# Moving a decoder block's transposes from TensorE to DMA transposes

**Profile.** How to read it: one execution, slowest core, us unless ns; L and a number is a source line. 1 busy time by engine, 2 the same in 40 slices (tenths; PEclk the granted TensorE clock), 3 DMA queues, 4 the chain that set the end, 5 groups by cost and what they waited for, 6 DMA issues and landing times.

```text
span 3260.5 us, 50561 instructions; the slowest of 8 cores (3250.2 to 3260.5 us)
## 1 busy us (share of the span) xinstructions
PE 3083.2 (95%) x16384; PEld 1489.9 (46%) x16384; DVE 1810.7 (56%) x3654; ACT 1015.7 (31%) x1584; POOL 577.3 (18%) x868
## 2 busy tenths in 40 slices
PE   3888999999999999999999999999999999999997
PEld 1343444444444444444444444444444444444453
DVE  3155465564647546465564646556475464646645
ACT  1222333323333332332323323332333323323331
POOL 1012022130201202012130211303012130211302
PEclk9989999999999999999999999999999999999999
DMA  7998444544435444444544445444354544445433
GB/s 178 213 226 224 169 149 155 188 170 157 163 141 188 174 166 161 154 165 155 188 168 148 171 142 189 169 156 175 139 180 155 176 168 160 156 152 184 166 117 120
DMA packets 98752, 544.46 MB, mean 167 GB/s; under 512 B 11074, under 2 KB 19266, under 8 KB 46148
## 3 DMA queue, kind: packets, MB, share of 16 engines
q1 hardware_dynamic: 76324, 477.74, 41.2%
q0 software_dynamic: 22176, 63.48, 9.0%
HBM read 512.37 MB, written 58.72 MB: 175 GB/s over the span
## 4 chain that ended last, share of the span: by engine, by line
PE 75%; DVE 9%; issue 6%; DMA 6%; POOL 3%; ACT 1%; DVEq 0%; SPq 0%; POOLq 0%; ACTq 0%
PE bank L343 39%; PE bank L335 15%; PE bank L414 6%; PE bank L437 5%; PE bank L349 3%; DMA ring<-wall 2%; DVE Hp L677 2%; DMA Xr<-x 2%; POOL Xr L934 1%; DVE Fp L673 1%; PE bank L479 1%; PE bank L477 1%; DVE F L824 1%; DVE Fp L674 1%; DMA Fp<-x 1%
## 5 line engine op out<-in xcount | busy, mean ns | idle before, releaser
L335 PE MATMUL bank<-ring,hT 128*128 128x512 bf16 x4096 | 929.0, 388 | 31.5 <-DVE Fp L674 23.7
L343 PE MATMUL bank<-hT,ring 128*128 128x512 bf16 x4096 | 899.8, 380 | 7.8 <-DMA ring<-wall 7.8
L335 PEld LDWEIGHTS bank<-ring,hT 128*128 128x128 bf16 x4096 | 405.2, 100 | 546.2 <-issue 99.2
L343 PEld LDWEIGHTS bank<-hT,ring 128*128 128x128 bf16 x4096 | 398.6, 98 | 479.7 <-issue 12.7
L542 ACT ACTIVATE junk<-Xr 128x1024 bf16<-128x1024 f32 x128 | 134.9, 1054 | 581.7 <-DVE Xr L804 499.3
L973 POOL TENSOR_TENSOR st_rs<-st_rs,mh 128x4 f32<-128x4 f32 x64 | 64.8, 1012 | 1267.9 <-DVE st_rs L747 1267.9
L717 DVE TENSOR_TENSOR Bp<-bank,cpk 128x512 bf16<-128x512 f32 x64 | 42.4, 683 | 432.4 <-PE bank L359 432.4
L343 PE MATMUL bank<-retT,ring 128*128 128x512 bf16 x1024 | 237.5, 380 | 21.9 <-ACT retT L579 21.9
L414 PE MATMUL bank<-ring,mergedT 128*128 128x512 bf16 x1024 | 231.8, 382 | 22.2 <-DVE mergedT L796 16.2
L437 PE MATMUL bank<-ring,h1T 128*128 128x512 bf16 x1024 | 243.3, 381 | 0.0
L343 PE MATMUL bank<-gu,ring 128*128 128x512 bf16 x1024 | 238.4, 381 | 2.4 <-DMA ring<-wall 2.4
(11 more groups left out here) (85 smaller groups left out, 3403.2 us busy)
## 6 DMA issues: line engine op xcount, KB each, us to landing
ring<-wsc SPq DMA_DIRECT2D x360, 1024.0 KB, 6.3
Fp<-x SPq DMA_DIRECT2D x64, 512.0 KB, 11.9
Xr<-x SPq DMA_DIRECT2D x64, 512.0 KB, 9.2
out<-Xr POOLq DMA_DIRECT2D x64, 512.0 KB, 5.0
ring<-wall POOLq DMA_DIRECT2D x24, 1024.0 KB, 19.5
wsc<-ring SPq DMA_DIRECT2D x24, 1024.0 KB, 17.8
cs<-cstab SPq DMA_DIRECT2D x16, 384.0 KB, 9.2
pb<-p POOLq DMA_DIRECT2D x64, 64.0 KB, 3.8
```

The lines of the kernel that those rows point to most:

```text
L335: ins = h.matmul(o, lhsT=hv[:, kt, chunk(c)], rhs=w[:, kt, :], start=(kt == 0), stop=(kt == 7))
L343: ins = h.matmul(o, lhsT=w[:, kt, chunk(m)], rhs=src[:, kt, :], start=(kt == 0), stop=(kt == 7))
```

**Timings so far.**

- time, median of runs: 3263.02 us
- profiled execution: its time / span of its slowest core: 3262.07 / 3260.5 us
- spans of the eight cores: 3250.2 to 3260.5 us
- granted TensorE clock, mean: 0.98
- TensorE matmul busy: 3083.2 us, 95% of the span
- VectorE / ScalarE / GpSimd busy: 1810.7 (56%) / 1015.7 (31%) / 577.3 us (18%)
- TensorE transposes of Hp tiles (2048 of 128x128): 147.5 us busy
- data moved by the DMA queues: 544.46 MB, mean 167 GB/s
- SyncE's queue, share of the 16 DMA engines: 41.2%

**Computes.**

```python
h = rms_norm(x, g_mixer)
q, k, v, ret_gate, su, sv, sgu_gate, merge_ret, merge_sgu = split(h @ w_in)      # 8192 columns
q, k = rotary(q), rotary(k)                                                      # 4 heads of 128
ret = unit_norm(retention(q, k, v)) * silu(ret_gate)      # chunkwise, with a state carried from chunk to chunk
sgu = gelu(su) * (ws_causal @ unit_norm(gelu(sv)) + bs) * silu(sgu_gate)
merged = sigmoid(merge_ret) * (ret @ w_ret_out) + sigmoid(merge_sgu) * (sgu @ w_sgu_out)
x = x + merged @ w_out
x = x + sigmoid(rms_norm(x, g_ple) @ w_ple_gate) * (p @ w_ple_proj)              # p: 256 wide
out = rms_norm(x, g_final)
```

**Patch.** The transposes on TensorE, their PSUM groups and the copies out of PSUM are gone. SyncE issues a DMA transpose for each chunk (`turn_h`, `turn_qk`, `turn_ret`, `turn_x1`: 128x1024 bf16, SBUF to SBUF, 16 in a stage) on the queue that carries its loads, at the places shown in its program. The gains are now multiplied in SBUF by VectorE after the transpose has landed (`h_gain`, `x1_gain`), and qxT is made from qkT. Hp has one fixed slot per chunk for the four tiles in turn, so a write into it waits for the transpose that reads the tile before. p is laid out turned by the host and loaded once a stage. The output projection runs spatial column blocks 4 to 7 first, then retention and spatial blocks in alternation, then retention blocks 0 to 3; the ring blocks of the two branches change places to match. VectorE gates the retention part in its PSUM bank instead of in an F2 slot.

```diff
-OR_ORDER = (6, 7, 0, 1, 2, 3)
+OUTP = (("s", 4), ("s", 5), ("s", 6), ("s", 7), ("r", 4), ("s", 0), ("r", 5), ("s", 1), ("r", 6), ("s", 2), ("r", 7),
+        ("s", 3), ("r", 0), ("r", 1), ("r", 2), ("r", 3))
 
 def v3(ap, a, b):
...
-            def transposes(name, src, n):
-                pb = claim(*name).bitcast(BF16)
-                for k in range(n):
-                    ins = h.transpose(out=pb[:, chunk(k)], in_=src[:, chunk(k)], identity=ident[:])
-                done(ins, *name)
-
-            def a_tr(s, c):
-                h.wait_ge(a_h, 4 * s + c + 1)
-                transposes(("at", s, c), hp_h(s, c), 8)
             def ret_s(s, c):
                 o = claim("rs", s, c)
...
                     h.wait_ge(*slot_in(s, b))
                 if dt == 4:
                     for c in range(NCH):
-                        h.wait_ge(*evac("rt", s, c))
+                        h.wait_ge(tr_r[c], 16 * (s + 1))
                 projT(("or", s, dt), retT, b, dt % 4)
             def d_st(s, c):
...
                     w = blk(B_WO + hf)
                     if c == 0:
                         h.wait_ge(*slot_in(s, B_WO + hf))
-                        h.wait_ge(merged_done, 8 * s + 8)
+                        for dt in range(8):
+                            h.wait_ge(*evac("or", s, dt))
                     o = claim("d", s, c, hf)
                     for kt in range(8):
                         ins = h.matmul(o, lhsT=mergedT[:, kt, chunk(c)], rhs=w[:, kt, :], start=(kt == 0), stop=(kt == 7))
                     done(ins, "d", s, c, hf)
-            def d_tr(s, c):
-                h.wait_ge(*evac("d", s, c, 0))
-                h.wait_ge(*evac("d", s, c, 1))
-                transposes(("dt", s, c), hp_x1(s, c), 8)
-                i = 4 * s + c
-                h.wait_ge(p_in[i % 3], 16 * (i // 3 + 1))
-                transposes(("pt", s, c), Pb[:, i % 3], 2)
-
...
                     for k2 in range(2):
-                        ins = h.matmul(o, lhsT=pt[:, k2, :], rhs=wpp[:, k2, half(hf)], start=(k2 == 0), stop=(k2 == 1))
+                        ins = h.matmul(o, lhsT=PT[:, k2, chunk(c)], rhs=wpp[:, k2, half(hf)], start=(k2 == 0), stop=(k2 == 1))
                     done(ins, "ep", s, c, hf)
-            h.wait_ge(id_in, 16)
-            for c in range(NCH):
-                a_tr(0, c)
             for s in range(nst):
-                nxt = s + 1 < nst
                 hv = hTv(s)
                 for c in range(NCH):
-                    h.wait_ge(*evac("at", s, c))
+                    h.wait_ge(hT_done, c + 1 if s == 0 else 4 + 8 * s)
                     for j in range(2):
                         proj(("qk", s, c, j), s, c, B_Q + j)
                 for c in range(NCH):
...
-                for c in range(NCH):
-                    h.wait_ge(rope_done, 4 * s + c + 1)
-                    transposes(("qt", s, c), hp_rot(s, c), 8)
                 if s == 0:
                     h.wait_ge(const_pool, 2)
                     h.wait_ge(const_dve, 6)
...
-                    h.wait_ge(*evac("qt", s, c))
+                    h.wait_ge(qx_done, 4 * s + c + 1)
...
                 for dt in range(8):
                     h.wait_ge(*evac("mix", s, dt))
-                outp_s(s, 4)
-                outp_s(s, 5)
-                outp_s(s, 6)
-                ret_t(s, NCH - 1)
-                outp_r(s, 4)
-                outp_r(s, 5)
-                for i, dt in enumerate(OR_ORDER):
-                    if dt != 6:
+                for br, dt in OUTP:
+                    if br == "s":
                         outp_s(s, dt)
-                    outp_r(s, dt)
-                    if nxt and i in (1, 3, 5):
-                        a_tr(s + 1, i // 2)
-                if nxt:
-                    a_tr(s + 1, 3)
-                d_st(s, 0)
-                d_st(s, 1)
-                d_tr(s, 0)
-                d_st(s, 2)
-                d_tr(s, 1)
-                d_st(s, 3)
-                d_tr(s, 2)
-                e_st(s, 0)
-                d_tr(s, 3)
-                e_st(s, 1)
-                e_st(s, 2)
-                e_st(s, 3)
+                    else:
+                        outp_r(s, dt)
+                for c in range(NCH):
+                    d_st(s, c)
+                for c in range(NCH):
+                    e_st(s, c)
 
         @block.scalar
...
                 h.wait_ge(a_rstd, 4 * s + c + 1)
                 if s > 0:
-
-                    h.wait_ge(*full("rt", s - 1, 3))
-                h.activation(out=hp_h(s, c), in_=Fp[:, c], func=AF.Copy, scale=st_a[:, c, 1:2]).then_inc(a_h, 1)
+                    h.wait_ge(tr_r[c], 16 * s)
+                h.activation(out=Hp[:, c], in_=Fp[:, c], func=AF.Copy, scale=st_a[:, c, 1:2]).then_inc(a_h, 1)
             def est(s, c):
                 h.wait_ge(d_rstd, 4 * s + c + 1)
...
-            def a_tr(s, c):
-                k, _ = U[("at", s, c)]
-                h.wait_ge(*full("at", s, c))
-                if s >= 2 and c == 0:
-                    h.wait_ge(*full("mg", s - 2, 1, 7))
-                h.tensor_tensor(out=hTv(s)[:, :, chunk(c)], in0=v3(bank[k][:].bitcast(BF16), 8, 128),
-                                in1=GMIX.unsqueeze(2).to_broadcast([128, 8, 128]), op=ALU.mult).then_inc(bank_evac[k], 1)
+            def h_gain0(c):
+
+                hv = hTv(0)[:, :, chunk(c)]
+                h.wait_ge(tr_h[c], 16)
+                h.tensor_tensor(out=hv, in0=hv, in1=GMIX.unsqueeze(2).to_broadcast([128, 8, 128]), op=ALU.mult).then_inc(hT_done, 1)
+
+            def h_gain(s):
+                for c in range(NCH):
+                    h.wait_ge(tr_h[c], 16 * (s + 1))
+                for kt in range(8):
+                    h.tensor_scalar(out=hTv(s)[:, kt, :], in0=hTv(s)[:, kt, :], scalar1=GMIX[:, kt:kt + 1], scalar2=None,
+                                    op0=ALU.mult).then_inc(hT_done, 1)
             def qk(s, c):
                 t4 = cs4(s)
...
+                if s > 0:
+                    h.wait_ge(tr_x[c], 16 * s)
+                h.tensor_tensor(out=Hp[:, c], in0=Fp[:, (2 * c) % 4], in1=Fp[:, (2 * c + 1) % 4], op=ALU.add).then_inc(rope_done, 1)
+
+            def qx(s, c):
+                if c == 0 and s > 0:
+                    h.wait_ge(*full("rr", s - 1, 3, 1))
+                h.wait_ge(tr_q[c], 16 * (s + 1))
+                h.tensor_tensor(out=qxT[:, :, chunk(c)], in0=qkT[:, 0:4, chunk(c)], in1=XIm, op=ALU.mult).then_inc(qx_done, 1)
             def sv(s, c):
                 i = 4 * s + c
...
-            def or_(s, i, dt):
+                h.tensor_tensor(out=F2[:, i], in0=bank[k][:], in1=sig, op=ALU.mult).then_inc(bank_evac[k], 1)
+
+            def or_(s, dt):
+
                 k, _ = U[("or", s, dt)]
                 sig = sigl[:, dt, :] if dt < 4 else mergedT[:, dt - 4, :]
-                a_, b_ = f2_slot(s, "a", dt), F2[:, f2[("b", dt)][0]]
+                n = 8 * s + retention.index(dt) + 1
                 h.wait_ge(*evac("mg", s, 0, dt))
                 h.wait_ge(*full("or", s, dt))
-                h.tensor_tensor(out=a_, in0=bank[k][:], in1=sig, op=ALU.mult).then_inc(bank_evac[k], 1)
-                h.wait_ge(*evac("or", s, dt))
-                h.tensor_tensor(out=mergedT[:, dt, :], in0=a_, in1=b_, op=ALU.add).then_inc(merged_done, 1)
+                h.tensor_tensor(out=bank[k][:], in0=bank[k][:], in1=sig, op=ALU.mult).then_inc(gated_r, 1)
+                h.wait_ge(gated_r, n)
+                h.wait_ge(*evac("os", s, dt))
+                h.tensor_tensor(out=mergedT[:, dt, :], in0=bank[k][:], in1=F2[:, f2[dt][0]], op=ALU.add).then_inc(bank_evac[k], 1)
             def dst(s, c):
                 h.wait_ge(xr_in[c], 16 * (s + 1))
+                if s + 1 < nst:
+                    h.wait_ge(tr_h[c], 16 * (s + 2))
+                else:
+                    h.wait_ge(tr_r[c], 16 * (s + 1))
                 for hf in range(2):
                     k, _ = U[("d", s, c, hf)]
                     h.wait_ge(*full("d", s, c, hf))
-                    h.tensor_tensor(out=hp_x1(s, c)[:, half(hf)], in0=bank[k][:], in1=Xr[:, c, half(hf)], op=ALU.add)
+                    h.tensor_tensor(out=Hp[:, c, half(hf)], in0=bank[k][:], in1=Xr[:, c, half(hf)], op=ALU.add)
                     h.tensor_tensor(out=Xr[:, c, half(hf)], in0=bank[k][:], in1=Xr[:, c, half(hf)], op=ALU.add).then_inc(bank_evac[k], 1)
-            def d_tr(s, c):
+            def x1_gain(s, c):
                 i = 4 * s + c
-                k, _ = U[("dt", s, c)]
-                h.wait_ge(*full("dt", s, c))
-                if i >= 3:
-                    h.wait_ge(*full("ep", (i - 3) // 4, (i - 3) % 4, 1))
-                h.tensor_tensor(out=v3(H1T[:, i % 3], 8, 128), in0=v3(bank[k][:].bitcast(BF16), 8, 128),
-                                in1=GPLE.unsqueeze(2).to_broadcast([128, 8, 128]), op=ALU.mult).then_inc(bank_evac[k], 1)
-                k, _ = U[("pt", s, c)]
-                h.wait_ge(*full("pt", s, c))
```

(207 more changed lines are left out.)

50 lines of the change are left out of this document (10 added, 40 removed).

**Outcome.** Change in run time: +6.9%.

| | before | after |
|---|---|---|
| time, median of runs | 3263.74 us | 3498.21 us |
| ratio to before, 95% interval | | 1.0694 (1.0671 to 1.0716) |
| span of the profiled core | 3260.5 us | 3496.7 us |
| granted TensorE clock, mean | 0.98 | 0.944 to 0.949 |
| TensorE matmul busy | 3083.2 us (95%) | 3024.8 us (87%) |

Slower by 7%. The last lines of the table are differences of the starts of qk in TensorE's timeline; 14 steady stages at 12.6 us make 176 us, the first stage 38, the last 20, the start 2: together the 236 us between the two spans.

The account below looks back on a forecast made before the run. TensorE, busy in 95% of the span, was taken as the bound. Minus 9, plus 8, plus 5 give plus 4 us a stage; sixteen stages and an 8 us longer start make plus 72: 3335 us, range 3205 to 3450.

Parts of the forecast that it names:

- What TensorE saves: Transposes leaving TensorE, 7.65 us, and the 1.37 us wait for the last retT chunk: about 9 us less a stage.
- The wait for retT: Output projection waits for the last retention transpose, queued behind a weight block and four Xr loads: about 8 us a stage.
- The wait for su's block: su's weight block is loaded behind the fourth qk transpose, hence behind chunk 3's rotation: a wait of about 5 us.
- The turns of x1 have slack and should hide: The DMA transposes of x1 have some 7 us of slack, so they should add no time.
- a longer start: The start of the kernel becomes some 8 us longer, added once to the sum over sixteen stages.
- the forecast 4: Net growth of a stage in us: minus 9 saved, plus 8 for retT, plus 5 for su's block.

**Why the prediction was right in direction and wrong in size.**

**The main cause.** SyncE issues loads and transposes in one program and on one queue, and in three places the changed order makes TensorE wait for something that was held or queued: for the last transposed chunk of the retention output (retT), for the weight block of the su projection, and, through VectorE, for the rotation of q and k. With the Xr loads moved behind the fourth retention transpose, the su weight blocks ahead of the qk transposes, and the fourth x1 transpose ahead of two weight blocks, and nothing else changed, the ratio to the kernel before falls from 1.0694 to 0.9964. With the first two moves alone it is 1.0060; with either alone 1.0426 and 1.0379. And the kernel before, with no DMA transpose in it, takes 1.0332 when only its su blocks are held until the fourth rotation is done. The DMA transposes themselves are not the cost: all of them, and every other part of the change, are still in the kernel at 0.9964. An undisturbed one lands in 3.1 us, and a 1 MB weight block lands in 6.2 us against 6.3 before (6.6 with the three moves).

**What TensorE saves: right.** The prediction took 7.65 us of transposes and a wait of 1.37 us out of each stage. With the order mended in all three places a steady stage takes 192.9 us against 196.4, 3.5 less. The other 5.5 of the 9.0 us are found in its trace: 0.8 us of wait for retT, 1.2 for a PSUM bank, 1.2 more than before for the rotation, 1.4 more for the last merged block, and 0.9 more of matmuls at the lower clock. The first stage stays 27 us longer than before, so that little of the saving is left in the whole time.

**The wait for retT: right, a little too large.** Forecast was 8 us a stage, since the last retention transpose stands behind about 3 MB. It waited 5.1 us a stage in stages 1 to 15, and in every second stage the projection's first block waits up to 2.7 us more for a PSUM bank that still holds the retention output (19.4 us in all): with the transposes gone from the bank table this block falls on bank 4, which holds the last chunk's output, and not on bank 7 as before. With the Xr loads moved behind that transpose, the 76.6 us of wait for retT in these stages fell to 12.6. The transpose was issued at 1945.19 and landed 9.7 us later, where one with nothing ahead of it takes 3.1 us. The Trainium skill ("DMA: Bandwidth & Descriptors", section "Two DMAs through the same engine are not ordered") says that within one queue of one DMA engine descriptors start in order; the trace agrees, with these two landing times.

**The wait for su's block: right in kind, too small.** Forecast was 5 us a stage; it was 6.9 (103.6 us in fifteen stages). The term took the rotation to end about 1 us after 1892.7, where VectorE's timeline of the kernel before has it end at 1895.1: the term was 1.4 us too small there. That the rotation ends later in the changed kernel adds nothing to this wait, since sv ends later with it (1.2 us behind the rotation on average in the steady stages of both kernels). The issue of the fourth transpose, 1.23 us, then stands ahead of the block's; with the su blocks held until the same rotation in the kernel before, where no transpose stands ahead of them, the wait was 4.75 us. With the su blocks issued ahead of the qk transposes, the wait was gone from all steady stages. Taken together the waits for retT, its bank and su's block came to 13.2 us a stage where 13 was forecast; that is luck, since one was too large and the other too small by about as much.

**"The turns of x1 have slack and should hide": this step failed.** The fourth x1 transpose stands behind two weight blocks and landed 6.4 us after its issue, the others after about 3.1. The prediction gave these transposes some 7 us of slack; no run shows that slack. VectorE does its work in program order, so it stood idle for 5.3 us with the gating of the next chunks behind it, and in the stage shown reached the rotation of the next stage 16.4 us after TensorE had begun qk, where before it was 12.2. TensorE's waits for the rotation grew from 23.7 to 61.5 us, by 2.4 us a stage. Putting this one transpose ahead of the blocks, on top of the other two moves, took 1 per cent off the time and brought these waits from 61.9 to 43.1 us: its place in the queue made about half of the growth. What made the rest was not tested; VectorE still stood idle for 2.7 us a stage until x1 transposes landed.

**The clock: not in the sum at all, and the largest part that it lacks.** Each wait was counted at its own length. Adding the measured waits to what was saved gives 8.0 us a stage (minus 9.0; plus 5.1 and 1.2 for retT and its bank, 6.9 for su's block, 2.4 for the rotation, 1.4 for the last merged block ahead of d); the stage grew by 12.6. What is left, 4.6 us, is the clock: behind the wait for su's block it was 0.72 for 6 us, and 20 matmuls took 5.9 us where 34 later took 7.0. A count in the two traces gives the same sum. Most matmuls of 512 columns start 216 ns before the next; in a steady stage 34 of the changed kernel take longer than 240 ns, most of them 427, against 9 in the kernel before. What they take beyond 216 ns is 6.5 us a stage against 1.9, and 2.1 of it stands in su, sg and mg. That su's matmuls lose 2 us a stage because of the wait ahead of them was shown by the run without that wait; which wait the others stand behind was not tested one by one, but with all three moves the 6.5 us fell to 2.8. The Trainium skill ("TensorE: Matmul & The Clock Gate", Part 1) says that the throttled level of 1.2 GHz is the default and that activity releases it; the trace agrees, with a mean of 0.54 over the first 6 us after a wait of 4.9 us when the su blocks were held in the kernel before.

**The first and last stage.** The prediction added 8 us for a longer start. The first stage alone grew by 38 us, with one wait of 47.1 us for retT: there SyncE's queue also carries the store of every cast weight block, each waiting for its cast, and the issue of the first retention transpose took 27.9 us. The last stage grew by 20 us, of which 2 are left with the three moves; it was not taken apart.

In sum, the prediction gave plus 72 us where the ratio gives plus 226 (0.0694 of 3263.74): it had the right mechanism and two of its three places, counted the third as hidden, and priced no wait for the clock behind it. Of the 8.6 us by which a steady stage grew beyond the forecast 4, the clock is 4.6, the late rotation 2.4, su's wait 1.9 and the last merged block 1.4, while the wait for retT with its bank came out 1.7 smaller. Most of the rest is the first stage, 38 us longer where 8 were added. That the time would rise through waits made by the order of SyncE's queue was forecast, with a chance of 0.52 for a rise of over 2%.

**What to carry to other kernels.**

When work moves from an engine to a DMA queue, go through the issuing engine's program as through any in-order engine's: for each issue ask what it waits for, and what behind it was free to go and now is not. Put issues that are ready early, or wanted soon, ahead of those that wait for a result or that nobody needs yet; here three such swaps, with no other edit, were worth 7 per cent, while the change that had been meant to pay was worth about 2 per cent of a steady stage and 0.4 per cent of the whole. Whether a second queue for the transposes would do the same was not tried. And price a wait of TensorE at more than its length: with nothing but the su blocks held in the kernel before, waits of 4.75 us cost 7 each.

**What the runs showed of the hardware.**

- A DMA transpose of 128x1024 bf16 from SBUF to SBUF landed in 3.1 us, and its issue held SyncE for 1.23 us, against 0.32 for a 1 MB block (both from SyncE's timeline). Behind 3 MB in the queue the issue itself took 5.30 us, and in the first stage, behind the stores of the cast weight blocks, 27.93 us: what stands ahead in the queue can hold the issue, and SyncE with it. What sets its length was not tested.
- Sixteen transposes a stage raised the number of DMA packets from 98752 to 362020, with 280498 under 512 B against 11074, and the queue's share of the DMA engines' time from 41.2% to 50.7%. The weight blocks still landed in 6.2 us (6.3 before), and in 6.6 us with the three moves, where that share was 56.1%.
- After a wait of 4.90 us TensorE's granted clock was 0.54 on average over the first 6 us of the matmuls, and after one of 5.63 us it was 0.72; both times it was 1.00 after that. The levels are 2.4 GHz (1.00) and 1.2 GHz (0.50). After the wait of 2.92 us for retT in the stage shown it stayed at 1.00.
